# ScalarE's silu of the next head's values: from one place in the recurrence to two halves, two and three steps later

## The diff under test

The silu of head h+1's values, 128 x 1024, stood in one ScalarE instruction at the end of step i = 3. It becomes two instructions of 128 x 512, the first at the end of step i = 5 and the second at the end of step i = 6, behind that step's evictions. The semaphore that tells of it is raised by the second half. Before the loop (head 0's values) nothing changes.

```diff
-SILU_V_AT = 3
+SILU_V_AT = (5, 6)
...
+            def silu_values(h, half):
+                v = cv_v[:, HALF * half:HALF * half + HALF]
+                act.wait_ge(conv_step, (3 * h + 3) * CONV_K)
+                mv = act.activation(v, v, ACT.Silu)
+                if half:
+                    mv.then_inc(silu_done, 1)
...
-                    if more and i == SILU_V_AT:
-                        silu(h + 1, 2)
+                    if more and i in SILU_V_AT:
+                        silu_values(h + 1, SILU_V_AT.index(i))
```

## What the kernel has to compute

```python
def gated_deltanet_mixer(h, w_in, conv_w, A_log, dt_bias, out_norm_w, w_out):
    proj = h @ w_in
    qkv = jax.nn.silu(centred_conv(proj[..., :3 * DN_WIDTH], conv_w))
    z = proj[..., 3 * DN_WIDTH:4 * DN_WIDTH]
    ...
    v = qkv[..., 2 * DN_WIDTH:].reshape(shp)
    ...
    o_fwd = chunk_gated_delta(q, k, v, beta[:, :, 0], g[:, :, 0])
    o_bwd = chunk_gated_delta(q[:, ::-1], k[:, ::-1], v[:, ::-1],
                              beta[:, ::-1, 1], g[:, ::-1, 1])[:, ::-1]
    o = o_fwd + o_bwd
    ...
    return o @ w_out

def chunk_gated_delta(q, k, v, beta, g):
    ...
    sol = lax.linalg.triangular_solve(A, rhs, left_side=True, lower=True, unit_diagonal=True)
    u, w = sol[..., :DV], sol[..., DV:]
    ...
    def step(state, xs):
        qk_i, qd_i, w_i, u_i, kd_i, gl_i = xs
        v_new = u_i - jnp.einsum('bhcd,bhde->bhce', w_i, state)
        out = jnp.einsum('bhcd,bhde->bhce', qd_i, state) + jnp.einsum('bhcs,bhse->bhce', qk_i, v_new)
        state = state * jnp.exp(gl_i)[..., None, None] + jnp.einsum('bhcd,bhce->bhde', kd_i, v_new)
        return state, out
```

## Where the time went without the edit

| what | value |
|---|---|
| three timed executions | 1442.23, 1589.32 and 1590.64 us |
| the profiled execution | 1443.79 us |
| its span on the slowest core (core 3) | 1441.6 us |
| spans of the eight cores | 1428.8 to 1441.6 us |
| TensorE busy | 1272.3 us, 88% |
| VectorE busy | 835.4 us, 58% |
| ScalarE busy | 600.8 us, 42% |
| mean granted TensorE clock, core 3 | 0.949 |
| TensorE, VectorE, ScalarE busy from 1021.30 to 1093.50 us (one head) | 64.80, 57.76, 35.99 us |

### One profiled run, no edit

The page is one execution under the profiler, slowest core; times in us unless marked ns, Lnnn a source line. Parts: engine busy times, 40 slices in busy tenths (PEclk is TensorE's granted clock), DMA queues, the critical chain, the costliest instruction groups (busy, mean ns, idle before and its releaser), DMA issues. The chain is left out here.

```text
span 1441.6 us, 19320 instructions; the slowest of 8 cores (1428.8 to 1441.6 us)
## 1 busy us (share of the span) xinstructions
PE 1272.3 (88%) x7255; PEld 1094.0 (76%) x7255; DVE 835.4 (58%) x1708; ACT 600.8 (42%) x1341; POOL 254.0 (18%) x156
## 2 busy tenths in 40 slices
PE   3999999999999999996789878898989898986876
PEld 1778888888888888885566767787878787875755
DVE  5532255225532355226567796878788888888623
ACT  3344433433333434343234534545454545454422
POOL 1311112111211121112333422010102010101103
PEclk9999999999999999998789999999999999999768
DMA  7512221122112211203220321222222212121002
GB/s 205 94 30 60 47 58 30 42 62 60 31 38 66 60 34 41 60 15 117 74 93 4 93 77 34 47 56 50 55 53 51 55 48 56 48 55 41 11 30 88
DMA packets 75140, 81.79 MB, mean 57 GB/s; under 512 B 30848, under 2 KB 59656, under 8 KB 74792
## 3 DMA queue, kind: packets, MB, share of 16 engines
q1 hardware_dynamic: 75048, 80.55, 22.1%
HBM read 70.31 MB, written 10.22 MB: 56 GB/s over the span
## 5 line engine op out<-in xcount | busy, mean ns | idle before, releaser
L571 PE MATMUL bank<-h_hi,w_hi 128*128 128x512 f32 x672 | 274.7, 409 | 5.5 <-POOL w_lo L2129 5.5
L571 PE MATMUL bank<-h_hi,w_lo 128*128 128x512 f32 x672 | 264.0, 393 | 0.0
L571 PE MATMUL bank<-h_lo,w_hi 128*128 128x512 f32 x672 | 263.1, 392 | 0.0
L2129 POOL TENSOR_TENSOR w_lo<-w_raw,w_hi 128x1024 fp32r<-128x1024 f32 (+1 forms) x64 | 150.2, 2349 | 612.3 <-ACT w_hi L1759 612.3
L1205 DVE SCALAR_TENSOR_TENSOR arena<-bank,arena 128x384 f32<-128x384 f32 (+2 forms) x96 | 51.6, 538 | 249.0 <-PE bank L642 248.7
L571 PEld LDWEIGHTS bank<-h_hi,w_hi 128*128 128x128 f32 x672 | 127.3, 189 | 29.0 <-issue 6.2
L571 PEld LDWEIGHTS bank<-h_hi,w_lo 128*128 128x128 f32 x672 | 126.7, 189 | 28.0
L571 PEld LDWEIGHTS bank<-h_lo,w_hi 128*128 128x128 f32 x672 | 127.4, 190 | 22.6
L1759 ACT ACTIVATE w_hi<-w_raw 128x1024 fp32r<-128x1024 f32 (+1 forms) x88 | 89.6, 1022 | 69.0 <-PE bank L571 43.0
L1796 ACT ACTIVATE arena<-bank 128x512 f32<-128x512 f32 (+1 forms) x96 | 50.3, 524 | 147.8 <-PE bank L654 147.5
L599 PE MATMUL bank<-h_hi,w_hi 128*128 128x512 f32 x240 | 105.2, 438 | 6.4 <-POOL w_lo L2129 2.5
(11 more groups left out here) (242 smaller groups left out, 2444.8 us busy)
## 6 DMA issues: line engine op xcount, KB each, us to landing
w_raw<-d_wA SPq DMA_DIRECT2D x40, 512.0 KB, 4.4
w_raw<-d_wB SPq DMA_DIRECT2D x40, 512.0 KB, 3.8
arena<-d_xT SPq DMA_DIRECT2D x16, 512.0 KB, 7.6
arena<-gate_rows SPq DMA_DIRECT2D x24, 256.0 KB, 5.1
arena<-xch SPq DMA_DIRECT2D x8, 528.0 KB, 4.7
xch<-arena SPq DMA_DIRECT2D x4, 528.0 KB, 6.9
xch<-arena SPq DMA_DIRECT2D x8, 264.0 KB, 5.3
arena<-bias_copies SPq DMA_DIRECT2D x16, 128.0 KB, 7.6
```

The costliest lines, as they stand in the source:

```text
L571: mm = pe.matmul(ps_proj[n][:, :], wt, ht, start=(r == 0), stop=(r == per - 1))
L2129: pool.tensor_tensor(w_lo[:, b, 0:n], w_raw[:, b, 0:n], w_hi[:, b, 0:n].bitcast(F32), ALU.subtract).then_inc(w_lo_done, 1)
```

## A guess before measuring

TensorE's matmuls, fill included, were taken to set the pace, VectorE close behind. 2.4 us less 0.35 us a head gave 6 x 2.05 = 12 us, from 1442.2 us to about 1430 us, range 1421 to 1440 us.

## Measured

Run time went down by 1.4%.

The changed kernel took 1421.89 us (median of four executions, 1420.47 to 1423.38). The ratio to the kernel before is 0.9862, with a 95% interval of 0.9838 to 0.9886: about 20 us less. The profiled execution took 1423.38 us, its cores 1410.4 to 1421.2 us. The mean over the eight cores went from 1434.7 to 1415.2 us.

What follows compares the result with a forecast made beforehand.

Steps and rivals of the forecast that it cites:

- ScalarE's table load and silu at the end of step 3: Heads with fill: 1.28 us load and 1.06 us silu precede step 4's first copy; TensorE idles 1.99 us until it.
- the load and the first half would find room behind step 5: ScalarE behind step 5: load and half a silu, about 1.85 us, fall into its idle 3.03 us.
- one table load would do: ScalarE behind step 6: the second half needs no load, since only copies lie between the halves.
- what one head gives back: Each of six heads with fill: 2.4 us less 0.35 us, about 2 us.
- The clock: TensorE after step 4's stall: fill matmuls of 0.63 us, clock low for some microseconds; with it TensorE gains up to 3.5 us.
- VectorE as a limit: VectorE, idle 2.80 us in the stall's window and nearly without idle time after it, can pass on 2.0 to 2.8 us.
- The cost at step 6: Behind step 6 ScalarE's idle time is 0.19 us, so the last step's copy comes about 0.35 us later.
- head 6's silu: Head 6 gains nothing, as the same work lands between short steps.
- The strongest way to be wrong: Step 6's delay reaches the values' transposes, about 1 us in seven heads; step 4's stall returns waiting for VectorE: 1449 us.

## Review

### Why the prediction was right in kind and too small in size

**What was right.** The prediction said that ScalarE's table load and silu at the end of step 3 held up step 4's copy, and through it TensorE, in the six heads with projection fill; that the load and the first half would find room behind step 5; that one table load would do; and that the kernel would be faster by less than 2%. The changed kernel took 0.9862 of the time before (0.9838 to 0.9886). 1421.89 us lies inside the range of 1421 to 1440 us, but at its very edge: the sum was 12 us and the gain was 20. The half silu took 0.63 us and not 0.55 (and 1.28 + 0.55 is 1.83, not 1.85), which cost nothing: behind it ScalarE was still idle for 1.08 us before step 6's copy.

**The main cause, shown.** TensorE stood idle for 1.99 us at step 4 of each of six heads for ScalarE, which was doing 2.34 us of table load and silu behind 1.06 us of weight split, and in 31 of 48 heads (six on each core) its clock then fell. Without that, step 3 to 4 takes 5.23 us instead of 7.38, and step 4 to 5 takes 4.64 us instead of 5.58. When ScalarE was given needless copies in that place, with the silu left where the change put it, the loss came back by dose: one copy of 1.06 us gave 5.96 us and 0.9910 of the time before, two gave 7.07 us and 0.9948, two and a part of a third gave 7.60 us and 0.9993. The ratio of one copy alone is not clear of the changed kernel's; the interval in the trace is. With the silu whole behind step 5 the kernel was as fast as with two halves (0.9879; heads of 67.92 against 67.94 us), so the halving is no part of the gain.

**The step that failed: what one head gives back.** The prediction took 2.4 us a head from the stall and the clock together, a middle of the 2.0 to 2.8 us that it held VectorE could pass on of TensorE's 3.5, and subtracted 0.35 us for the second half behind step 6: 2.05 us. A head gave 2.83 us, so six gave 17.0 us instead of 12.3. Three terms were off:

- The clock. After the wait TensorE's clock fell to 1.2 GHz in 31 of 48 heads (fill matmuls of 0.63 us against 0.39), and step 4 to 5 then took 6.0 us instead of 4.7 or so. That is 0.94 us a head in the mean. The prediction saw the low clock but held that VectorE could pass on little of it. It passed on nearly all: in the kernel before, the heads with the fall took 17.89 us from step 4 to the end of VectorE's substitution, those without it 16.73, and all heads of the changed kernel 16.62. Page "TensorE: Matmul & The Clock Gate" of the Trainium skill, section "HAM oscillation — how this bites in real kernels", tells of kernels in which TensorE's waits let its clock fall, so that the work behind them starts slowly. The trace agrees, with a granted clock of 0.60 over the four microseconds behind the wait.
- VectorE as a limit. It had been idle for 2.80 us at step 4, and that whole wait went, not a part of it: the stretch from step 4 to the end of its substitution lost 0.86 us, and from the head's start to that end 2.93 us were gained. Before, the chain of waits came to VectorE only behind step 5's products on TensorE, so in steps 4 and 5 TensorE, stall and slow clock included, set the pace; in the changed kernel the chain runs through VectorE from step 4 on.
- The cost at step 6. The second half lengthened step 6 to 7 by 0.21 us, but the stretch behind it shrank by 0.18 us, as the substitution on VectorE ended at its own time. The 0.35 us that the prediction subtracted were not on the path: from step 4 to that end it made no difference whether a half silu stood behind step 6 (16.62 us) or the whole one behind step 5 (16.67).

The chains of waits in head 2 show the second point, first of the kernel before (core 3, end of step 5), then of the changed one (core 5, step 4; start us, us, what):

```profile
1057.92 1.16 PE bank L599 x5
...
1059.53 0.35 PE bank L815 x4
...
1059.91 0.16 DVE arena L1436
1060.07 0.31 DVE arena L1519
```

```profile
1041.67 0.93 PE bank L599 x4
...
1043.12 1.22 DVE w_lo L1443
1044.34 0.32 DVE arena L1515
1044.69 0.41 DVE arena L1519
```

**What was not in the sum at all.** After the start of head 7 the cores were 2.6 us faster in the mean. There is no projection fill there, and its first steps had run with a low clock on six cores of eight (4.6 us from step 1 to 2 where 3.3 is usual); after the change on none. From step 0 to step 3 of head 7 that is 12.0 us before and 10.5 after, 1.6 us of the 2.6. With the silu of head 6 alone back at step 3 they were slow on three cores of eight (11.2 us), and on two of 48 in all traces that have it behind step 5 or later. So a part of this belongs to head 6's silu, of which the prediction said that it gains nothing. It gains nothing within head 6 (62.06 and 62.07 us). How a place in head 6 reaches the clock of head 7 is not shown, the times of that run (0.9879) can't separate it, and with these counts chance has a share in it. This part stays open, and so does the other 1 us, which lies mostly behind the last step, where cores of one kernel differ by more. That the measured time fell to the very edge of the range and not nearer its middle is in part the doing of these 2.6 us, for which the prediction had no term.

**The strongest way to be wrong** that the prediction named, a delay at step 6 that reaches the transposes of the values, did not come. The transposes of the values began right behind TensorE's fill, with no wait in any head on any core, as before the change. In head 2 (TensorE, core 5; L864 is the transposes):

```profile
1056.11 0.28 PE L599 MATMUL bank<-own_hi,w_lo 128*128 128x260 f32 x1
1056.23 1.03 PE L864 MATMUL bank<-ident,arena 128*128 128x128 f32 x8
```

### What to carry to other kernels

An engine at 42% busy can hold up the kernel in one place of a loop: look at what stands in program order just before the instruction that the busiest engine waits for, and move what has no hurry to where the trace shows that engine idle for longer than the work takes. Price such a wait with what follows it, the slow clock of TensorE behind the wait included, and read from the trace whether the next engine's own wait ends with the same event; if it does, the whole wait can come back, as 2.80 us of it did here. To prove where a delay comes from, put needless work of the same length in the old place, and raise it in steps.

### What the runs showed of the hardware

TensorE's granted clock fell to half behind waits of about 2.0 us (31 heads of 48) and 2.2 us (35 of 48), and in no head of 48 each behind waits of about 0.6 and 1.7 us. A wait of one and the same length (1.99 to 2.00 us) was followed by the fall in some heads and not in others, and a head with the fall took 1.16 us more up to the end of VectorE's substitution. So a wait can cost more than its length: from two copies to two and a part, step 3 to 4 grew by 0.53 us and step 4 to 5 by 0.92 us.

The change of table took 1.28 us on ScalarE and nothing visible beside it: before the change the silu began 0.01 us after the load ended, and the load 0.02 us after the weight split.
